# Modulation rows into columns: transposes and a strip sum in place of products by a fold matrix

## What was changed

Each unit's four 128-column blocks of `act2` are transposed into `MODB` with the identity, over the whole bank, and VectorE sums the four strips of the two wanted rows into the SBUF tile `mod` with one reduction (`strips_added`). Since all units now use the same columns of `MODB`, the transposes of unit i wait for the sum of unit i-1 (`mod_sum`). The two units of a pair are transposed behind chunks 6 and 7 of the stage's input product, instead of both behind chunk 6. Unit 11 is transposed one block later. The bias is added from `mod`.

```diff
             def mod_cols(i):
                 await_read(pe, TILE["mod", i])
+                if i:
+                    pe.wait_ge(s["mod_sum"], i)
                 for m in range(4):
-                    n = 2 * (4 * i + m)
-                    mm(ps[:, MODB, n:n + 2], act2[:, i % 2, m * P:(m + 1) * P], col("fold", 0, 2), True, True,
-                       s["mod_full"] if m == 3 else None)
+                    x = pe.transpose(ps[:, MODB, m * P:(m + 1) * P], act2[:, i % 2, m * P:(m + 1) * P], ident[:, :])
+                x.then_inc(s["mod_full"], 1)
...
-                    if c == 6:
-                        for u in units:
-                            mod_cols(u)
+                    if c >= 6 and units:
+                        mod_cols(units[c - 6])
...
             mod_cols(10)
+            split_gemm("ctx_b", 3, KD, ctx_hi, ctx_lo, first_m=2)
             mod_cols(11)
-            split_gemm("ctx_b", 3, KD, ctx_hi, ctx_lo, first_m=2)
...
-            def next_input(i, name):
+            def next_input(i, name, units):
...
                 tt(sq2[:, 0, :], sq2[:, 0, :], sq2[:, 1, :], ADD, s["sum_ready"])
                 weights_lo(first + KD)
+                strips_added(*units)
...
+            def strips_added(*units):
+                for i in units:
+                    dve.wait_ge(s["mod_full"], i + 1)
+                    x = ps[:, MODB, :].rearrange("p (m q v) -> p m v q", m=4, v=STRIP)[:, :, 0:2, :]
+                    dve.tensor_reduce(mod[:, 4 * i:4 * i + 4, :], x, AX_X, ADD).then_inc(s["mod_sum"], 1)
...
+            strips_added(0)
             output_squares(0, lambda j: weights_lo(chunks_by("ret_out", j)))
...
-            next_input(1, "ffn_in0")
+            next_input(1, "ffn_in0", (1, 2))
...
             def modulated(lo, hi):
-                return tt(mod[:, lo:hi, :], ps[:, MODB, 2 * lo:2 * hi].rearrange("p (a b) -> p a b", b=2), bm, ADD)
+                return tt(mod[:, lo:hi, :], mod[:, lo:hi, :], bm, ADD)
...
             arguments(1)
             arguments(2)
+            strips_added(5)
             weights_lo(lo0 + 2)
             scans(1)
+            strips_added(6)
             third_lo(1)
             weights_lo(lo0 + 3)
             scans(2)
             third_lo(2)
             weights_lo(lo0 + 6)
+            strips_added(7)
...
+            strips_added(10)
             weights_lo(s0 + 5)
-            dve.wait_ge(s["mod_full"], 12)
-            modulated(5 * KD, 6 * KD)
+            strips_added(11)
```

More of the change, by code:

```diff
@@ L395, in two_blocks @@
             "eq_ready", "sel_ready", "gath_full", "xg_ready", "sc_full", "sc_free", "gu_full", "gs_ready",
-            "hs_ready", "ht_full", "ht_ready", "y_full", "yp_ready", "ylo_ready", "thi_ready", "gcol_ready", "out_done", "held_in", "dve_step", "act_step", "a_hi_ready", "a_split", "gain_ready", "last_dve")}
+            "hs_ready", "ht_full", "ht_ready", "y_full", "yp_ready", "ylo_ready", "thi_ready", "gcol_ready", "out_done", "held_in", "dve_step", "act_step", "mod_sum", "a_hi_ready", "a_split", "gain_ready", "last_dve")}
         def bank(t):
@@ L2022, in _ @@
                 step(h)
+            strips_added(0)
             output_squares(0, lambda j: weights_lo(chunks_by("ret_out", j)))
             weights_lo(chunks_by("ret_out", 3))
-            next_input(1, "ffn_in0")
+            next_input(1, "ffn_in0", (1, 2))
             def modulated(lo, hi):
                 bm = col("b_mod", lo, hi - lo).unsqueeze(2).to_broadcast([P, hi - lo, 2])
-                return tt(mod[:, lo:hi, :], ps[:, MODB, 2 * lo:2 * hi].rearrange("p (a b) -> p a b", b=2), bm, ADD)
+                return tt(mod[:, lo:hi, :], mod[:, lo:hi, :], bm, ADD)
             def modulation():
+                dve.wait_ge(s["mod_sum"], 10)
                 settle(modulated(0, 5 * KD))
@@ L2048, in ffn @@
                     if j == 0:
-                        dve.wait_ge(s["mod_full"], 3 if layer == 0 else 10)
                         dve.wait_ge(s["rstd_ready"], 4 * layer + 3)
@@ L2064, in _ @@
             ffn(0)
-            next_input(2, "lru_u")
+            next_input(2, "lru_u", (3, 4))
             dve.memset(upad[:, :, 0:LPAD], 0.0).then_inc(s["pads_zero"], 1)
@@ L2120, in _ @@
             weights_lo(lo0 + 6)
+            strips_added(7)
             output_squares(2, lambda j: weights_lo(lo0 + 7 + j))
             weights_lo(lo0 + 10)
-            next_input(3, "ffn_in1")
+            next_input(3, "ffn_in1", (8, 9))
             ffn(1)
@@ L2181, in _ @@
             weights_lo(s0 + 7)
+            dve.wait_ge(s["mod_sum"], 12)
+            modulated(5 * KD, 6 * KD)
             taps_two("ctx_b", b_ctx, 1, KX)
```

## The program it belongs to

```python
def second_block(x, c, ctx, c_ctx, w_mod, b_mod, norm1, w_in, ...):
    for layer in range(DEPTH_2):
        mod_lat = jax.nn.silu(c) @ w_mod[layer] + b_mod[layer]
        mod_ctx = jax.nn.silu(c_ctx) @ w_mod[layer] + b_mod[layer]
        sh1, sc1, g1, sh2, sc2, g2 = jnp.split(mod_lat[:, None, :], 6, axis=-1)
        sh1c, sc1c, g1c, sh2c, sc2c, g2c = jnp.split(mod_ctx, 6, axis=-1)
        prj_c = modulate(rmsnorm(ctx, norm1[layer]), sh1c, sc1c) @ w_in[layer]
        prj_l = modulate(rmsnorm(x, norm1[layer]), sh1, sc1) @ w_in[layer]
        ...
```

## Where the time went without the edit

| | |
|---|---|
| time, median of 3 runs | 1499.65 us (1498.53 to 1503.2) |
| the profiled execution: its own time, its span | 1498.52 us, 1496.7 us |
| TensorE (PE) busy | 1419.0 us, 95% |
| VectorE (DVE) busy | 821.9 us, 55% |
| ScalarE (ACT) busy | 622.7 us, 42% |
| chain that ended last | PE 66%, DMA 15%, DVE 11%, ACT 5% |

### Profiler output for the unedited kernel

How to read it: one execution, slowest core, us unless ns; L and a number is a source line. 1 busy time by engine, 2 the same in 40 slices (tenths; PEclk the granted TensorE clock), 3 DMA queues, 4 the chain that set the end, 5 groups by cost and what they waited for, 6 DMA issues and landing times.

```text
span 1496.7 us, 23713 instructions
## 1 busy us (share of the span) xinstructions
PE 1419.0 (95%) x9884; PEld 1119.8 (75%) x9884; DVE 821.9 (55%) x1216; ACT 622.7 (42%) x899; POOL 85.6 (6%) x65
## 2 busy tenths in 40 slices
PE   7999999999999999999999998898999999899987
PEld 7989699999999798999989997695444443334334
DVE  5557847775469578776468877753222221222213
ACT  5554345444456756454455656643112112111112
POOL 2000000000003003020010002400000000000000
PEclk9999999999999999999999999998999999999999
DMA  9654347455474666454470232048999999999993
GB/s 376 236 196 169 113 175 303 175 199 190 169 282 179 241 256 251 163 200 175 170 290 2 102 155 113 1 175 343 410 430 428 425 429 429 428 428 428 426 428 152
DMA packets 28609, 383.22 MB, mean 256 GB/s; under 512 B 3248, under 2 KB 3376, under 8 KB 5344
## 3 DMA queue, kind: packets, MB, share of 16 engines
q1 hardware_dynamic: 27792, 377.71, 62.4%
q0 software_dynamic: 720, 4.11, 0.7%
HBM read 380.76 MB, written 1.05 MB: 255 GB/s over the span
## 4 chain that ended last, share of the span: by engine, by line
PE 66%; DMA 15%; DVE 11%; ACT 5%; issue 2%; SPq 0%; POOL 0%; DVEq 0%; ACTq 0%; POOLq 0%
PE ps L603 66%; DMA ring<-in_experts 15%; DVE w_lo L1827 3%; DVE work L1839 2%; ACT work L1298 1%; DVE work L1827 1%; ACT w_hi L1298 1%; DVE HM L1827 1%; ACT HM L1298 1%; DVE X L1839 1%; DMA ring<-in_dense 1%; DVE in_lo L1839 0%; DVE act L1827 0%; ACT L1298 0%; DVE SQ L1833 0%
## 5 line engine op out<-in xcount | busy, mean ns | idle before, releaser
L1827 DVE TENSOR_TENSOR w_lo<-ring,w_hi 128x1024 fp32r<-128x1024 f32 x272 | 339.7, 1258 | 213.9 <-ACT w_hi L1298 213.6
L603 PE MATMUL ps<-in_hi,w_hi 128*128 128x256 f32 x1376 | 392.6, 285 | 15.3 <-DVE w_lo L1827 14.8
L603 PE MATMUL ps<-in_hi,w_lo 128*128 128x256 f32 x1376 | 388.9, 283 | 0.0
L603 PE MATMUL ps<-in_lo,w_hi 128*128 128x256 f32 x1376 | 388.5, 282 | 0.0
L1298 ACT ACTIVATE w_hi<-ring 128x1024 fp32r<-128x1024 f32 x272 | 285.9, 1055 | 238.3 <-PE ps L603 234.3
L603 PE MATMUL ps<-ring,work 128*64 128x512 f32 (+2 forms) x1584 | 346.5, 585 | 25.3 <-DMA ring<-in_experts 13.2
L603 PEld LDWEIGHTS ps<-ring,work 128*64 128x64 f32 (+1 forms) x1584 | 115.4, 139 | 233.6 <-issue 209.1
L603 PEld LDWEIGHTS ps<-in_hi,w_hi 128*128 128x128 f32 x1376 | 261.5, 190 | 20.4 <-issue 17.1
L603 PEld LDWEIGHTS ps<-in_lo,w_hi 128*128 128x128 f32 x1376 | 261.6, 190 | 0.2
L603 PEld LDWEIGHTS ps<-in_hi,w_lo 128*128 128x128 f32 x1376 | 261.5, 190 | 0.0
L1298 ACT ACTIVATE work<-ps 128x512 f32<-128x512 f32 x64 | 37.7, 595 | 325.9 <-PE ps L1254 193.1
(11 more groups left out here) (279 smaller groups left out, 2030.7 us busy)
## 6 DMA issues: line engine op xcount, KB each, us to landing
ring<-in_experts SPq DMA_DIRECT2D x95, 2048.0 KB, 22.0
ring<-in_dense SPq DMA_DIRECT2D x82, 2048.0 KB, 8.4
ring<-in_dense SPq DMA_DIRECT2D x4, 512.0 KB, 8.1
cst<-in_ret_cst POOLq DMA_DIRECT2D x1, 1280.0 KB, 13.1
cst<-in_experts SPq DMA_DIRECT2D x1, 1280.0 KB, 11.1
X<-in_x SPq DMA_DIRECT2D x4, 256.0 KB, 7.3
cst<-in_ctx POOLq DMA_DIRECT2D x1, 1024.0 KB, 8.0
cst<-in_ssd_cst POOLq DMA_DIRECT2D x1, 1024.0 KB, 5.2
```

The costliest lines, as they stand in the source:

```text
L603: i = pe.matmul(o, l, r, start=start, stop=stop)
L1827: i = dve.tensor_tensor(out=o, in0=x, in1=y, op=op)
```

## Expected

TensorE was taken to set the end where the change acts. Losses of 2.4 us (pairs) and 3.7 (recurrent), less 1.4 saved, made 4.7 us slower, a little absorbed: 1504.2 us, range 1499.0 to 1508.5.

## Measured

Slower: a run takes 0.68% more time than it did.

The changed kernel takes 1510.66 us (median of 5 runs, 1509.63 to 1513.37) against 1499.76 us before: ratio 1.0068, 95% interval 1.0053 to 1.0084. It is 10.9 us slower; 4.4 us had been forecast, and the time lies above the range.

What follows compares the result with a forecast made beforehand.

Steps and rivals of the forecast that it cites:

- Four transposes save 0.47 us a unit: In every unit, four transposes take 0.47 us where fold products took 0.94; twelve units would save about 5.6 us.
- About 1.7 us three times, 5.2 us, against 2.8 us saved: At the three paired inputs TensorE waits about 1.7 us each for chunk 8's low part; six units save 2.8 us.
- 3.7 us lost in the recurrent stage, unit 5's saving with it: Recurrent stage: unit 6's transposes wait for unit 5's sum; 3.7 us lost, net of units 6 and 7's savings.
- Units 0, 10 and 11 save about 1.4 us: The units outside the paired inputs and recurrent stage keep their shorter TensorE work as a gain, about 1.4 us.
- The later stages swallow the stalls: Behind VectorE or expert loads, stalls vanish while shorter products count fully: about 1496 us; faster by over 0.3%: chance 0.07.

## Afterwards

### Why the prediction was wrong

The main cause of the measured 10.9 us is where the strip sums stand in VectorE's order. They make VectorE wait for TensorE ahead of work that TensorE needs next, and in the recurrent stage they make TensorE wait 6.76 us for a sum that VectorE made 7 us earlier once it stood earlier in the order. With the sums and transposes kept and only moved to earlier places (and one small memset with them), the kernel took 1497.4 us, 0.26% less than the 1501.5 us that the kernel before took in the same series (interval 0.13 to 0.39%); where the change put them they cost 0.68%. The direction and both places of the loss were forecast; their sizes were not.

- "Four transposes save 0.47 us a unit": right. Where nothing else bound the stage, a pair of units moved to a harmless place made its stretch 0.90 to 0.93 us shorter, as two units should.

- "About 1.7 us three times, 5.2 us, against 2.8 us saved", a net 2.4 us at the three inputs where a pair of units is transposed: too small, and the step that failed most. There VectorE now sums both units before it makes the low part of the next weight chunk, chunk 8. The three stretches lost 1.92, 3.04 and 1.07 us, 6.0 us net.

  The forecast priced TensorE's wait for one low part, 1.7 us each time, on the premise that TensorE sets the end there. The wait was near that at the first pair, 1.51 us (no row of the kernel before had the 0.3 us guessed in it for result and signal; in the trace the sum starts 0.04 us behind the end that the profile models for the transposes), but it was not the whole delay. VectorE owes two low parts (2.35 us) when its own wait ends, reaches the first feed-forward product at 253.21 us instead of 250.67, which is 1.92 us more than the 0.62 us that this run was late already, and passes all of it on: TensorE waited for chunk 8 and 1.01 us again ten microseconds later. At the second and third pair VectorE came out 3.17 and 1.08 us late, which again is the growth of the stretch to within 0.13 us. At the recurrent input a memset behind the sums also held up ScalarE's high part, so TensorE waited 2.77 us. With the transposes one chunk earlier, the low part of chunk 8 made between the two sums and the memset ahead of them, and the recurrent stage as in the change, all three losses were gone and the kernel took 1502.7 us, 0.08% over before; which of the three moves did how much was not measured.

- "3.7 us lost in the recurrent stage, unit 5's saving with it": measured 4.95 us. The wait itself was read rightly: unit 6's transposes wait for unit 5's sum, and the sum came right behind the last of the gate arguments, as forecast. What was left out, the second step that failed, is the clock. The granted clock, 1.00 there before, fell to 0.50 (the 1.2 GHz level) with the 6.76 us of idleness, and the 64 products behind the wait took 15.2 us instead of 13.9. The Trainium skill, page "TensorE: Matmul & The Clock Gate", section "What's actually happening", says that TensorE's clock has two levels and that activity, not idleness, keeps it at the upper one; the trace agrees, with 1.00 before and 0.50 behind the wait. With idle TensorE given products that nobody reads, the clock stayed at 1.00 and the stage was 1.78 us shorter (one profile); so the wait alone cost about 3.2 us, less than the 3.7 forecast, and the clock the rest. With the two sums moved to earlier places instead, it had its old length, 60.08 against 60.07 us.

- "Units 0, 10 and 11 save about 1.4 us": failed. From unit 0's rows to unit 1's rows is 55.46 us before and 55.47 after, since TensorE waits there for VectorE's low part of the gate, at the same place in both. At units 10 and 11 TensorE waits 0.56 us for the sum and 0.30 us for VectorE's low part of an input (0.23 before), and from their rows to that point is 24.63 us against 24.76, a gain of 0.1 us.

- "The later stages swallow the stalls", the way to a faster kernel: they didn't; from unit 10's rows to the end the run grew by another 0.50 us. What was swallowed is the saving, wherever VectorE or ScalarE was what a stage ended on.

The sum by what was measured is 6.0 for the pairs and 5.0 for the recurrent stage, nothing for the rest: 11.0 us, against 10.9 us timed.

### What to carry to other kernels

A cheaper way to do a small thing pays only where its engine is the bound, and a new wait holds up everything that stands behind it in an in-order queue: before moving work to another engine, list what that engine does next and who needs it. When a producer is held up, count what it owes when the wait ends and follow that engine through the next stretch, not only the first stall of the consumer. A result that goes through one shared buffer with a handshake wants its read as early as its data is there.

### What the runs showed of the hardware

A lower clock is not a loss by itself. Behind a wait of 2.77 us the granted clock was 0.60 on average over a stretch of 4 us (0.50 in three of its four microseconds), and keeping it at 1.00 brought nothing (89.53 against 89.39 us), because the stage ran at VectorE's pace; behind a wait of 6.76 us it cost 1.8 us, in a stretch of products that waited for nobody. Each of these is one profile of each kernel.
